# A decoder layer on eight cores: smaller weight pieces, a reordered attention stage, and half of the mixing residual through a diagonal on TensorE

## The diff under test

- The weights of the FFN come in pieces of 1024 columns, one slot each, where they came in pieces of two slots; those of keys and values come in two pieces instead of four. ScalarE and VectorE split 8 pieces ahead instead of 4 double ones; gate and up have four PSUM banks instead of two; the splitting of the FFN's first ten pieces comes before the first Silu.
- The own x is loaded by one DMA instead of two.
- u's last piece isn't split: TensorE multiplies with it in full float32. The first two pieces of u are split by halves. The neighbour's u is computed in two parts, the first before the scores. The bias of the previous block is masked by GpSimd straight from the table, in four steps by unit, with no copy by ScalarE between.
- In the attention stage, u's last products move before the transposes of the probabilities, and pooling before `attend(0)`.
- The products that hold the clock are gone. For channels 0 to 511 the transposed x1 is built on TensorE: x_own by the identity plus the scaled output by a diagonal matrix of the norm's factor (`diag`), added up in PSUM. For the other half VectorE adds the residual, and TensorE transposes it. VectorE's residual of the first half comes later, after two more splits.
- The row of the last norm's gains is loaded later, with the sixth group's first piece.

```diff
-PIECES = [("kv", i, 1, 512) for i in range(4)]
+PIECES = [("kv", i, 1, 1024) for i in range(2)]
 PIECES += [("q", i, 1, 1024) for i in range(4)]
 PIECES += [("u", i, 1, 1024) for i in range(4)]
 PIECES += [("out", i, 1, 1024) for i in range(8)]
 LAG = 2
 for _g in range(GROUPS):
-    PIECES += [("gate_up", 2 * _g + i, 2, 1024) for i in range(2)]
+    PIECES += [("gate_up", 4 * _g + i, 1, 1024) for i in range(4)]
     if _g >= LAG:
-        PIECES += [("down", _g - LAG, 2, 1024)]
-PIECES += [("down", GROUPS - 2, 2, 1024)]
+        PIECES += [("down", 2 * (_g - LAG) + c, 1, 1024) for c in range(FF_TILES)]
+PIECES += [("down", 2 * (GROUPS - 2) + c, 1, 1024) for c in range(FF_TILES)]
 PIECES += [("last", h, 1, 1024) for h in range(2)]
...
-WHOLE = ("kv",)
+WHOLE = [n for n, (what, i, _, _) in enumerate(PIECES) if what == "kv" or (what, i) == ("u", 3)]
+
+BY_HALVES = [PIECE[("u", i)] for i in range(2)]
...
-HOLD_CLOCK = 9
-HOLD_BETWEEN = 1
-AHEAD = 4
+AHEAD = 8
...
-BANK_GATE_UP = (7, 0)
+BANK_GATE_UP = (7, 0, 1, 2)
...
-            for h in range(2):
-                sp.dma_start(x_own[:, HALF * h:HALF * h + HALF], x2[OWN][:, HALF * h:HALF * h + HALF]).then_inc(x_in[h], 16)
+            sp.dma_start(x_own[:, :], x2[OWN]).then_inc(x_in, 16)
             load_piece(PIECE[("kv", 0)])
+            sp.dma_start(x_halo[:, :], x2[HALO]).then_inc(halo_in, 16)
             load_piece(PIECE[("kv", 1)])
-            sp.dma_start(x_halo[:, :], x2[HALO]).then_inc(halo_in, 16)
-            load_piece(PIECE[("kv", 2)])
-            load_piece(PIECE[("kv", 3)])
-            for i in range(4):
+            load_piece(PIECE[("q", 0)])
+            for i in range(1, 4):
                 load_piece(PIECE[("q", i)])
             load_piece(PIECE[("u", 0)])
             load_piece(PIECE[("u", 1)])
...
-            nc.gpsimd.affine_select(bias[:, :, CUR, :], near_bias, [[0, HEADS], [-1, TOK]], ALU.is_ge, MASKED, base=0,
-                                    channel_multiplier=1).then_inc(bias_ready, 1)
-            pool.wait_ge(before_ready, 1)
-            nc.gpsimd.affine_select(bias[:, :, PREV, :], bias[:, :, PREV, :], [[0, HEADS], [1, TOK]], ALU.is_gt, MASKED,
-                                    base=0, channel_multiplier=-1).then_inc(bias_ready, 1)
+            for u in range(UNITS):
+                slots = slice(SLOTS_PER_UNIT * u, SLOTS_PER_UNIT * u + SLOTS_PER_UNIT)
+                nc.gpsimd.affine_select(bias[:, slots, CUR, :], near_bias[:, slots, :], [[0, SLOTS_PER_UNIT], [-1, TOK]],
+                                        ALU.is_ge, MASKED, base=0, channel_multiplier=1).then_inc(bias_ready, 1)
+                nc.gpsimd.affine_select(bias[:, slots, PREV, :], near_bias[:, slots, :], [[0, SLOTS_PER_UNIT], [1, TOK]],
+                                        ALU.is_gt, MASKED, base=0, channel_multiplier=-1).then_inc(bias_ready, 1)
...
+                elif n in BY_HALVES:
+                    nc.scalar.copy(half(n, HI)[:, 0, 0:HALF], whole(n)[:, 0, 0:HALF]).then_inc(first_hi, 1)
+                    last = nc.scalar.copy(half(n, HI)[:, 0, HALF:D], whole(n)[:, 0, HALF:D])
...
+            load_table(ACT.Exp)
             high(PIECE[("q", 0)])
...
-
-            act.wait_ge(bias_in, 16)
-            act.wait_ge(meant, 2)
-            nc.scalar.activation(bias[:, :, PREV, :], near_bias, ACT.Identity, bias=before).then_inc(before_ready, 1)
             await_used(act, PIECE[("q", 3)])
             act.wait_ge(rs_ready, 2)
             nc.scalar.activation(q_tok[:, :], ps[:, BANK_Q, :], ACT.Copy, scale=rs_q).then_inc(q_ready, 1)
             high(PIECE[("u", 2)])
-            high(PIECE[("u", 3)])
...
             exponentials(0)
             exponentials(1)
+            act.wait_ge(u_full, 1)
+            nc.scalar.activation(u_tok[:, OWN, :], ps[:, BANK_U[OWN], :], ACT.Copy, scale=rs_of[OWN]).then_inc(u_own_ready, 1)
             probs_by_keys(0)
-            await_used(act, PIECE[("u", 3)])
-            nc.scalar.activation(u_tok[:, OWN, :], ps[:, BANK_U[OWN], :], ACT.Copy, scale=rs_of[OWN]).then_inc(u_own_ready, 1)
             high(PIECE[("out", 0)])
-            attended_hi(0)
             high(PIECE[("out", 1)])
             act.wait_ge(pooled_full, 1)
             nc.scalar.copy(pooled[:, :, :], ps[:, BANK_POOLED, :].rearrange("p (g t) -> p g t", g=POOL_GROUPS)).then_inc(pooled_ready, 1)
+            attended_hi(0)
...
+            high(FFN_PIECES[0])
...
+            for at in range(3, 10):
+                high(FFN_PIECES[at])
             act.wait_ge(x1_ready, 4)
...
+            silu_of(0)
             for at, n in enumerate(FFN_PIECES):
                 what, i, _, _ = PIECES[n]
-                if what == "gate_up" and i % 2 == 1:
-                    silu_of(i // 2)
-                    if i > 1:
-                        hidden_hi(i // 2 - 1)
-                if at + AHEAD < len(FFN_PIECES):
+                if what == "gate_up" and i % 4 == 3 and i > 3:
+                    silu_of(i // 4)
+                    if i > 7:
+                        hidden_hi(i // 4 - 1)
+                if what == "gate_up" and i == 9:
+                    hidden_hi(0)
+                if 10 <= at + AHEAD < len(FFN_PIECES):
                     high(FFN_PIECES[at + AHEAD])
...
             dve.wait_ge(out_squared, 1)
             nc.vector.tensor_scalar(mix_part, mix_sum[:, 0:1], EPS, None, ALU.add).then_inc(mix_part_ready, 1)
             nc.vector.tensor_tensor(scaled[:, 0:HALF], ps[:, BANK_OUT[0], :], g_mix[:, 0:HALF], ALU.mult).then_inc(out_scaled, 1)
+
+            def scale_out(i):
+
+                cols = slice(256 * i, 256 * i + 256)
+                nc.vector.tensor_tensor(scaled[:, cols], ps[:, BANK_OUT[i // 2], 256 * (i % 2):256 * (i % 2) + 256],
+                                        g_mix[:, cols], ALU.mult).then_inc(out_scaled, 1)
+
             dve.wait_ge(out_squared, 2)
-            nc.vector.tensor_tensor(scaled[:, HALF:D], ps[:, BANK_OUT[1], :], g_mix[:, HALF:D], ALU.mult).then_inc(out_scaled, 1)
+            scale_out(2)
             dve.wait_ge(mix_rooted, 1)
             nc.vector.reciprocal(mix_rs, mix_root).then_inc(mix_rs_ready, 1)
             dve.wait_ge(mix_rs_ready, 1)
 
+            nc.vector.tensor_scalar(diag, ident, mix_rs, None, ALU.mult).then_inc(diag_ready, 1)
+            scale_out(3)
+
             def residual(i):
                 cols = slice(256 * i, 256 * i + 256)
-                dve.wait_ge(out_scaled, i // 2 + 1)
+                dve.wait_ge(out_scaled, max(1, i))
                 nc.vector.scalar_tensor_tensor(out=x1[:, cols], in0=scaled[:, cols], scalar=mix_rs, in1=x_own[:, cols],
                                                op0=ALU.mult, op1=ALU.add).then_inc(x1_ready, 1)
 
             def ffn_input_lo(i):
-                dve.wait_ge(x1_hi, 2 * i + 2)
                 for t in (2 * i, 2 * i + 1):
+                    dve.wait_ge(x1_hi, 2 * i + 2)
                     nc.vector.scalar_tensor_tensor(out=x1g_t[:, LO, t, :], in0=ps[:, BANK_X1[i], P * (t % 2):P * (t % 2) + P],
                                                    scalar=g_pre_ffn[:, t:t + 1], in1=x1g_t[:, HI, t, :].bitcast(F32),
                                                    op0=ALU.mult, op1=ALU.subtract).then_inc(x1_lo, 1)
 
-            for i in range(4):
-                residual(i)
-            for i in range(4):
-                ffn_input_lo(i)
-            low(FFN_PIECES[1])
+            residual(2)
+            residual(3)
+            ffn_input_lo(0)
+            ffn_input_lo(1)
             low(FFN_PIECES[2])
+            ffn_input_lo(2)
+            ffn_input_lo(3)
+            low(FFN_PIECES[3])
+            low(FFN_PIECES[4])
+            residual(0)
+            residual(1)
+            for at in range(5, 10):
+                low(FFN_PIECES[at])
             dve.wait_ge(x1_rooted, 1)
...
-                await_lo(n)
+                if n in BY_HALVES:
+                    pe.wait_ge(first_lo, BY_HALVES.index(n) + 1)
                 for k in range(2):
                     t = 2 * i + k
-                    last = product(ps[:, BANK_U[OWN], :], [xg[:, p, t, :] for p in (HI, LO)], weights(n, HALF * k, HALF),
-                                   t == 0, t == KD - 1)
-                last.then_inc(used, 1)
+                    if n in WHOLE:
+                        await_landed(pe, n)
+                        last = nc.tensor.matmul(ps[:, BANK_U[OWN], :], x_t[:, OWN, t, :], whole_weights(n, HALF * k, HALF),
+                                                start=False, stop=t == KD - 1)
+                    else:
+                        if n not in BY_HALVES or k == 1:
+                            await_lo(n)
+                        last = product(ps[:, BANK_U[OWN], :], [xg[:, p, t, :] for p in (HI, LO)], weights(n, HALF * k, HALF),
+                                       t == 0, False)
+                last.then_inc(u_full if n in WHOLE else used, 1)
...
+            def pool_input_near(part):
+
```

(137 more changed lines are left out.)

72 lines of the change are left out of this document (34 added, 38 removed).

## The program it belongs to

```python
def reference(x, g_pre_mix, w_in, w_pool, pool_scale, rel_bias, sinks, w_out,
              g_post_mix, g_pre_ffn, w_gate, w_up, w_down, g_post_ffn):
        ...
        h = rmsnorm(x, g_pre_mix[l])
        proj = h @ w_in[l]                         # (1024, 1024) @ (1024, 1280)
        u = proj[..., :POOL_WIDTH]                 # 512 columns, then q 512, k 128, v 128
        ...
        pool_out = multiscale_pool(u, w_pool[l], pool_scale[l])
        attn_out = sliding_window_attention(q, k, v, rel_bias, sinks[l])
        mix = jnp.concatenate([pool_out, attn_out], axis=-1) @ w_out[l]     # 1024 x 1024
        x = x + rmsnorm(mix, g_post_mix[l])
        h = rmsnorm(x, g_pre_ffn[l])
        f = (jax.nn.silu(h @ w_gate[l]) * (h @ w_up[l])) @ w_down[l]        # d_ff = 2816
        x = x + rmsnorm(f, g_post_ffn[l])
    return x
```

## Baseline

| what | value |
|---|---|
| measured times | 162.66 and 171.92 us, median 167.29 us |
| profiled execution, its own time | 163.36 us |
| profiled execution, span of the slowest core | 161.6 us (the cores: 157.9 to 161.6) |
| TensorE busy | 150.3 us (93%), 703 products |
| VectorE busy | 129.8 us (80%) |
| ScalarE busy | 113.7 us (70%) |
| GpSimd busy | 6.8 us (4%) |
| DMA | 46.90 MB, mean 290 GB/s over the span |
| all splits' low parts (VectorE, line 505) | 46 instructions, 90.7 us |
| all splits' high parts (ScalarE, line 353) | 46 instructions, 75.6 us |
| mean granted TensorE clock of the eight cores | 0.960 to 0.982 |

### Profiler output for the unedited kernel

How to read it: one execution, slowest core, us unless ns; L and a number is a source line. 1 busy time by engine, 2 the same in 40 slices (tenths; PEclk the granted TensorE clock), 3 DMA queues, 4 the chain that set the end, 5 groups by cost and what they waited for, 6 DMA issues and landing times.

```text
span 161.6 us, 1945 instructions; the slowest of 8 cores (157.9 to 161.6 us)
## 1 busy us (share of the span) xinstructions
PE 150.3 (93%) x703; PEld 119.9 (74%) x703; DVE 129.8 (80%) x152; ACT 113.7 (70%) x145; POOL 6.8 (4%) x11
## 2 busy tenths in 40 slices
PE   6889799969999998999999999999999999999960
PEld 6768576547688886688888888888888888888840
DVE  0591895997896999899999987898879888897333
ACT  3442977568899789998678675786768767864440
POOL 1300006000000004000000000000000000000000
PEclk9999999999999889999889989999899989999997
DMA  6699999999999999999999999999999999910003
GB/s 149 191 295 275 362 339 319 338 349 328 370 316 334 326 330 331 334 332 363 341 359 335 310 365 341 347 343 349 310 349 337 363 341 326 300 79 0 0 0 132
DMA packets 9085, 46.90 MB, mean 290 GB/s; under 512 B 1010, under 2 KB 1138, under 8 KB 4980
## 3 DMA queue, kind: packets, MB, share of 16 engines
q1 hardware_dynamic: 8930, 46.70, 86.7%
q10 hardware_dynamic: 146, 0.09, 0.2%
HBM read 46.26 MB, written 0.52 MB: 289 GB/s over the span
## 4 chain that ended last, share of the span: by engine, by line
PE 67%; DVE 11%; DMA 11%; SPq 4%; ACT 2%; issue 2%; DVEq 0%
PE ps L694 21%; PE ps L696 21%; PE ps L695 21%; DMA raw<-w_u 11%; DVE split L505 6%; SPq L289 3%; DVE logits L564 2%; PE ps L902 2%; PE ps L873 1%; DVE xg L638 1%; ACT split L353 1%; PE ps L815 1%; PE ps L825 1%; SPq L293 0%; DVE x_halo L688 0%
## 5 line engine op out<-in xcount | busy, mean ns | idle before, releaser
L505 DVE TENSOR_TENSOR split<-raw,split 128x2048 fp32r<-128x2048 f32 (+1 forms) x46 | 90.7, 1986 | 15.0 <-ACT split L353 14.5
L353 ACT CAST split<-raw 128x2048 fp32r<-128x2048 f32 (+1 forms) x46 | 75.6, 1649 | 17.9 <-PE ps L696 12.4
L694 PE MATMUL ps<-split,xg 128*128 128x512 f32 x104 | 42.0, 404 | 1.7 <-DVE split L505 1.6
L695 PE MATMUL ps<-split,xg 128*128 128x512 f32 x104 | 41.1, 395 | 0.0
L696 PE MATMUL ps<-split,xg 128*128 128x512 f32 x104 | 41.1, 395 | 0.0
L694 PEld LDWEIGHTS ps<-split,xg 128*128 128x128 f32 x104 | 19.8, 191 | 7.6 <-DVE split L505 2.0
L694 PE MATMUL ps<-split,mix_t 128*128 128x512 f32 x60 | 25.4, 423 | 0.0
L696 PE MATMUL ps<-split,mix_t 128*128 128x512 f32 x60 | 24.3, 405 | 0.0
L695 PE MATMUL ps<-split,mix_t 128*128 128x512 f32 x60 | 24.3, 405 | 0.0
L696 PEld LDWEIGHTS ps<-split,xg 128*128 128x128 f32 x104 | 19.8, 191 | 4.3
L695 PEld LDWEIGHTS ps<-split,xg 128*128 128x128 f32 x104 | 19.8, 191 | 3.8
(11 more groups left out here) (102 smaller groups left out, 120.6 us busy)
## 6 DMA issues: line engine op xcount, KB each, us to landing
raw<-w_gate_up SPq DMA_DIRECT2D x22, 1024.0 KB, 19.2
raw<-w_down SPq DMA_DIRECT2D x10, 1024.0 KB, 18.3
raw<-w_out SPq DMA_DIRECT2D x8, 512.0 KB, 17.7
raw<-w_q SPq DMA_DIRECT2D x4, 512.0 KB, 11.6
raw<-w_u SPq DMA_DIRECT2D x4, 512.0 KB, 16.3
raw<-w_kv SPq DMA_DIRECT2D x4, 256.0 KB, 6.9
raw<-w_last SPq DMA_DIRECT2D x2, 512.0 KB, 20.8
x_own<-x SPq DMA_DIRECT2D x2, 256.0 KB, 4.2
```

The costliest lines, as they stand in the source:

```text
L353: last = nc.scalar.copy(half(n, HI), whole(n))
L505: last = nc.vector.tensor_tensor(half(n, LO), whole(n), half(n, HI).bitcast(F32), ALU.subtract)
L694: nc.tensor.matmul(to, x[HI], w[HI], start=start, stop=False)
L695: nc.tensor.matmul(to, x[HI], w[LO], start=False, stop=False)
```

## Expected

The prediction took TensorE to bound the kernel from 65.6 us on, so that feeding the FFN earlier saves time: 1.5 + 2.0 - 0.3 = 3.2 us off 163.0 us gives 159.8 us, range 156.5 to 164.0.

## On the chip

Slower: a run takes 2.1% more time than it did.

The change made the kernel slower: 167.22 us median of 11 runs (166.10 to 169.45) against 163.37 us median of 10 runs of the kernel before; the ratio is 1.0213, 95% interval 1.017 to 1.0256. The forecast was 159.8 us.

A forecast was written before the change was run, and what follows sets the result against it.

The forecast's parts named there:

- The attention stage would let the output projection begin 1.5 us earlier: Attention stage: one split fewer, earlier logits and a filled 1.28 us wait start the output projection about 1.5 us earlier.
- The mixing norm and the first splits would give 2 us: Mixing norm to first FFN splits: later residuals, halved splits and the moved g_last broadcast save 2 us.
- Silu now comes late, but four PSUM banks cover it; 0.3 us may be lost: FFN start: four PSUM banks cover the later Silu, at a loss of perhaps 0.3 us.
- The opposite case: Mixing norm without holding products: TensorE's clock falls, some 5 us of products take twice as long, 166 us; slower 0.11.
- The change leaves that work as it is: FFN from 65.6 us on: TensorE still has six products for each piece of 1024 columns.
- without a wait worth naming to the end: FFN from the second group on: TensorE runs through, 20.00 of 20 us busy between 80 and 100 us.

## Review

### Why the prediction was wrong

The main cause: the change puts the FFN's first hidden results behind weight splits in ScalarE's and VectorE's programs, and TensorE, though 2.7 us earlier than before at the third group, then waits 4.1 us for them (3.5 to 4.1 over the eight cores) and, on the slowest core, runs its next twelve products at half clock, 2.4 us more. On the slowest cores the time from the third group's first product to the end is 96.9 us after (68.70 to 165.6) against 90.2 before (71.41 to 161.6), 6.7 us more, and the wait and the half clock come to 6.5. That they match so closely is in part luck: in this stretch the core of before also has some 20 us at a granted clock of 0.81 and the core of after some 15, by estimate 1 us more lost before, so that about 1 us of after's loss stays unexplained. The stronger evidence is the experiment: with only the order of these two programs changed, at the FFN's start and at its end, the ratio to the kernel before went from 1.0213 to 0.9884, with the diagonal, the missing holding products, the loads and everything else as after.

Point by point:

- **The attention stage would let the output projection begin 1.5 us earlier: right for the stage, wrong for the projection.** From q's first product to the first of the output projection it took 25.6 us before (17.39 to 43.00) and 23.7 after (18.97 to 42.68), 1.9 us less, and the wait of 1.28 us ahead of the probabilities' transposes is gone. But the projection began only 0.3 us earlier, since the start was 1.6 us later on that core: x in one load and keys' and values' weights in two, TensorE waited 1.45 us for the table with the identity ahead of its first transposes, and its first eight products with keys' and values' weights took 3.78 us against 2.26. The prediction didn't look at the start. With the start's loads put back q's first product came at 16.1 to 16.7 us on all cores, and the early waits in the FFN stayed.
- **The mixing norm and the first splits would give 2 us: right, but hardly by the diagonal.** From the projection's first product to the third group's first it took 28.4 us before and 26.0 after. Part of that is the clock of 0.81 that the core of before had there; without it, the kernel before with halved loads took 28.2 to 28.6 and the kernel after in all its variants with the diagonal 26.0 to 26.1, 2.2 us less. With the old mixing norm in the kernel after it took 26.2: the diagonal brings the FFN's first product 0.5 us forward and is worth 0.1 to 0.2 us one group later. The rest belongs to the other changes of the stage, which weren't taken apart.
- **"Silu now comes late, but four PSUM banks cover it; 0.3 us may be lost": this is the step that failed.** The banks let TensorE go on with gate and up, to 74.5 us; then it needs the second group's hidden transposed and the first group's back in SBUF. The first group's hidden was there at 70.2 us, but the second came at 76.7 after five splits, and the low part of the first transposed hidden at 79.4 after two more, though the transposes that it needs were done at 71.8. The term was 6.5 us and not 0.3. The number could be worked out ahead: the new program puts five splits before the second hidden and two more before the transposed one, and in the kernel before a pair of double splits took VectorE 4.5 us, so 1.1 us for each half.
- **The opposite case was named at the wrong place.** It was a fall of the clock over the norm, where the holding products went. On no core did the clock fall to half there; on the slowest it stayed at 1.00 (55 to 75 us, with stretches of 0.3 and 0.8 us without work), and the 0.81 of six other cores was there before the change too, with the holding products. It fell to 0.50 behind the two waits of 1.9 and 2.2 us, where before the change there was no wait. With 14 unread products put into these two waits the `down` products behind them came at 0.23 instead of 0.43 us and the ratio went from 1.0213 to 1.0129, though the intervals overlap. The Trainium skill, "TensorE: Matmul & The Clock Gate", section "What's actually happening", says that the throttled state is the default and activity releases it. The trace agrees: on the slowest core the clock was halved behind the waits and full again after twelve products, at 84.5 us.
- **"The change leaves that work as it is": it also changed the weight stream.** Pieces of 1024 columns are loads of 512 KB with rows of 4 KB instead of 1 MB with 8 KB, and the rate between 30 and 130 us is 332 to 334 GB/s on the eight cores against 338 to 341. In the kernel before, loads of half the size alone gave a ratio of 1.017. The Trainium skill, "DMA: Bandwidth & Descriptors", section "Rules for kernel authors", asks for at least 1 MiB per DMA for the highest bandwidth. The runs agree: splitting the 1 MB loads lowered the rate and pairing the 512 KB loads raised it; whether the size of a load or its rows' width does it, they don't tell.

How the two causes stand to each other took four combinations, as ratios to the kernel before:

| | order as after | order changed at both ends |
|---|---|---|
| loads of 512 KB | 1.0213 (1.017 to 1.0256) | 0.9884 (0.9796 to 0.9973) |
| loads of 1 MB | 1.0221 (1.0174 to 1.0267) | 0.9831 (0.9775 to 0.9886) |

With the order as after, the faster stream is worth nothing, since TensorE is late by its early waits. With the order changed it may be worth half a per cent; the intervals overlap. In the kernel before, the slower stream cost 1.7%. Its own program has the last group's hidden behind the last splits, which wait for the last weights, and TensorE's wait there grew from at most 1.1 to 2.0 us, with seven or eight products at half clock behind it on three cores. So the prediction's "without a wait worth naming to the end" holds for the core it was read from, but not for all: three cores of before waited 0.4 to 1.1 us there.

The first explanation also failed. Taking the early waits away alone gave a ratio of 1.0257 (166.8 us), no gain: TensorE then came earlier to the end of the FFN and waited 3.5 to 4.9 us on every core for the tenth group's transposed hidden, behind the splits of the last pieces, and half clock followed there too. The gain only came when both places were mended: 0.9884 (160.2 us, on a chip where the kernel before takes 162.1).

Open: what the diagonal is worth at the end of the kernel. With the whole mixing norm of the kernel before put into the kernel after, the ratio was 1.016 (1.0066 to 1.0254), and the early waits hide whatever its 0.1 to 0.2 us became. Open too: what the new loads at the start cost once the order is mended. In the profiled execution with the order changed and loads of 1 MB, the core with the latest start (q's first product at 20.7 us, the others at 15.1 to 18.9) was also the slowest, 158.7 us against 154.0 to 157.2; no run put the start back there.

### What to carry to other kernels

An engine that works in program order serves two customers here, splits far ahead and a short chain that TensorE needs soon: when work is issued further ahead, check for each step of the chain how many microseconds of other work stand before it, at the first and the last turn of the loop too. A wait removed may pay nothing until the next one of its kind is removed as well, so look in the trace of the mended kernel at where the wait went before giving up the explanation. And halving a piece for the sake of finer splits needn't halve its DMA.

### What the runs showed of the hardware

- Two waits of 1.9 and 2.2 us with 0.4 us of work between them were followed by twelve products at half clock, 2.4 us lost on top of 4.1; behind one wait of 3.87 us at the end of the FFN it was the next ten or so. The price isn't fixed: in one execution the eight cores had nearly the same two waits, and 13 to none products at half clock behind them. Stretches of 0.8 and 0.3 us over the mixing norm did nothing to the clock.
- A granted clock of 0.81 came up on all eight cores in the profiled executions of before and after, for 15 to 30 us of each core, and in no profile of the experiments; products then follow each other at 0.26 instead of 0.23 us.
- While GpSimd copied the last norm's gains across the partitions, VectorE's splits took longer: 5.45 us for two double ones where the next pair took 4.50, and, where the change had moved it to 82 us, 3.31 us for two single ones against 2.35.
- Eight cores that all stream weights got 338 to 341 GB/s each with loads of 1 MB and 328 to 334 with 512 KB, in every kernel of this study; the DMA engines were shown as fully busy in both.
